# Two norms' sums and evictions reordered, and sparse attention run with its turns three steps and its values four steps behind its scores

### What does this kernel compute?

```python
def rmsnorm(x, g):
    xf = x.astype(jnp.float32)
    y = xf * lax.rsqrt(jnp.mean(xf * xf, axis=-1, keepdims=True) + EPS)
    return (y * g.astype(jnp.float32)).astype(x.dtype)

def swiglu_ffn(x, w_gu, w_down):
    gate, up = jnp.split(x @ w_gu, 2, axis=-1)
    return (jax.nn.silu(gate) * up) @ w_down

def nsa_mixer(xn, w_in, pe_k, k_w1, k_b1, k_w2, pe_v, v_w1, v_b1, v_w2, b_gate, w_out):
    ...
    kc = compress_blocks(kvh(kc), pe_k, k_w1, k_b1, k_w2)
    vc = compress_blocks(kvh(vc), pe_v, v_w1, v_b1, v_w2)
    ...
    gates = jax.nn.sigmoid(gates.reshape(bsz, s, g, r, NSA_BRANCHES) + b_gate.reshape(g, r, NSA_BRANCHES))
    def query_block(s0):
        ...
        p_cmp = masked_softmax(sc, cmp_end[None, :] <= t[:, None])
        o_cmp = jnp.einsum('bgrqn,bngd->bqgrd', p_cmp.astype(vc.dtype), vc)
        ...
        p_slc = masked_softmax(ss, sel_mask)
        o_slc = jnp.einsum('bgrqk,bgqkd->bqgrd', p_slc.astype(v_sel.dtype), v_sel)
        ...
        p_win = masked_softmax(sw, win_mask)
        o_win = jnp.einsum('bgrqk,bkgd->bqgrd', p_win.astype(v_win.dtype), v_win)
        out = gb[..., 0:1] * o_cmp + gb[..., 1:2] * o_slc + gb[..., 2:3] * o_win
```

### Which lines change?

In the first feed-forward layer the sum over the partitions moves behind the first half of the second group, and the wait for all four copies of the banks behind its second half; ScalarE makes one more high part ahead of the root. In the attention stage VectorE forms the low part of the gate weights before the norm's reduction, ScalarE instead of VectorE writes the position terms into `cmpX`, the mask constant is made later, the turn of the reciprocal moves from behind projection 6 to behind projection 7, and projections 8 and 9 go ahead of the gate product, which no longer waits for that turn's copy directly behind it. In the attention loop the turn moves from two to three steps behind the scores and the values from three to four; the turn of the compressed weights and its copy move into the products ahead of the loop.

```diff
             def group(i, loop=0):
                 gate_up(i, 0, loop)
+                if first and i == 1:
+                    pe.wait_ge(*self.kept.at(1))
+                    self.sums_pe(pe, 4)
                 gate_up(i, 1, loop)
+                if i == 1:
+                    pe.wait_ge(*self.kept.at(4))
                 if i:
                     down(i - 1, loop, i == 1, False)
...
             gate_up(0, 1, 0)
-            pe.wait_ge(*self.kept.at(1))
-            self.sums_pe(pe, 4)
+            if not first:
+                pe.wait_ge(*self.kept.at(1))
+                self.sums_pe(pe, 4)
...
-            pe.wait_ge(*self.kept.at(4))
             group(1)
...
                 if i == 0:
+                    if first:
+                        self.make_high(act, self.ahead(tile_b(i)))
                     self.root_act(act, 4)
-                    self.make_high(act, self.ahead(tile_b(i)))
+                    if not first:
+                        self.make_high(act, self.ahead(tile_b(i)))
...
-                if n == 6:
-                    self.columns_pe(pe, 4, turned_r)
+            self.columns_pe(pe, 4, turned_r)
+            project(8)
+            project(9)
             pe.wait_ge(*made_r.at(1))
             pe.wait_ge(*gsplit.at(2))
             for k in range(KD):
...
             last.then_inc(gsum.sem, 1)
-            project(8)
+            pe.wait_ge(*fd.at(5))
+            pe.wait_ge(*positions.at(2))
+            hidden(0)
             pe.wait_ge(*grows.at(1))
...
             last.then_inc(gturn.sem, 1)
-            project(9)
-            pe.wait_ge(*fd.at(5))
-            pe.wait_ge(*gsplit.at(4))
-            hidden(0)
...
-                             between={2: lambda: scores(0), 4: lambda: scores(1), 6: lambda: scores(2)})
+                             between={2: lambda: scores(0), 4: lambda: scores(1), 5: compressed_turn, 6: lambda: scores(2)})
...
-            for n in range(2, NS + 3):
-                if 3 <= n < NS:
+            for n in range(3, NS + 4):
+                if n < NS:
                     scores(n)
-                if 2 <= n < NS + 2:
-                    turn(n - 2)
-                if n >= 3:
-                    values(n - 3)
+                if n < NS + 3:
+                    turn(n - 3)
+                if n >= 4:
+                    values(n - 4)
...
             self.spread_act(act, gain)
+            act.wait_ge(*small.at(16 * 9))
+            s_.activation(gw_parts[0], gw, ACT.Copy).then_inc(gsplit.sem, 1)
             self.make_high(act, G + 2)
             self.banked_squares_act(act, sq)
-            act.wait_ge(*small.at(16 * 9))
-            s_.activation(gw_parts[0], gw, ACT.Copy).then_inc(gsplit.sem, 1)
             self.make_high(act, G + 3)
+            act.wait_ge(*z.at(6))
+            for i in range(2):
+                s_.activation(X[i][:, 4 * T:].rearrange("p (j s) -> p j s", s=2)[:, :, 0],
+                              pe_[:, 16 * i:16 * i + 16], ACT.Copy).then_inc(positions.sem, 1)
             self.root_act(act, 4)
...
             self.spread_dve(dve, gain)
+            dve.wait_ge(*gsplit.at(1))
+            v_.tensor_tensor(gw_parts[1], gw, gw_parts[0].bitcast(F32), ALU.subtract).then_inc(gsplit.sem, 1)
             self.keep_dve(dve, (0,))
             self.reduce_dve(dve, sq)
             self.keep_dve(dve, (1, 2, 3))
-            dve.wait_ge(*gsplit.at(1))
-            v_.tensor_tensor(gw_parts[1], gw, gw_parts[0].bitcast(F32), ALU.subtract).then_inc(gsplit.sem, 1)
-            dve.wait_ge(*z.at(6))
-            for i in range(2):
-                v_.tensor_copy(X[i][:, 4 * T:].rearrange("p (j s) -> p j s", s=2)[:, :, 0],
-                               pe_[:, 16 * i:16 * i + 16]).then_inc(gsplit.sem, 1)
-            v_.tensor_scalar(cneg, cm, -1.0, -NEG, ALU.add, ALU.mult).then_inc(gsplit.sem, 1)
             self.root_dve(dve)
...
-            for n in range(7):
+            for n in range(8):
                 unit(n)
             self.columns_dve(dve, 4, turned_r, made_r)
-            unit(7)
+            unit(8)
+            unit(9)
...
-                if n >= 2:
-                    dve.wait_ge(*stn.at(n - 1))
-                    if n >= 4:
-                        dve.wait_ge(*spv.at(n - 3))
-                    v_.tensor_copy(PT[n % 2][:, 1, :], ps[7][:, 0:384]).then_inc(spd.sem, 1)
+                if n >= 3:
+                    m = n - 3
+                    dve.wait_ge(*stn.at(m + 1))
+                    if m >= 2:
+                        dve.wait_ge(*spv.at(m - 1))
+                    v_.tensor_copy(PT[m % 2][:, 1, :], ps[7][:, 0:384]).then_inc(spd.sem, 1)
```

More of the change, by code:

```diff
@@ L1632, in nsa @@
             "at_o_high", "at_o_low")
+        positions, = self.counters("nsa_positions")
         gain = self.gains[:, 4, :]
@@ L1767, in scores, with compressed_turn @@
                 last.then_inc(sco.sem, 1)
+            def compressed_turn():
+                pe.wait_ge(*csum.at(1))
+                pe.wait_ge(*hready.at(2))
+                for a in range(2):
+                    for t in range(TT):
+                        last = nc.tensor.transpose(ps[7][:, (2 * a + t) * P:(2 * a + t + 1) * P],
+                                                   Sc[:, t, 8 * a:8 * a + 8, :].rearrange("p h n -> p (h n)"), self.ident)
+                last.then_inc(cpt.sem, 1)
             pe.wait_ge(*fd.at(18))
             self.moving_cols(pe, [ps[t][:, :] for t in range(TT)], G, 14, self.xT, vdone,
-                             between={2: lambda: scores(0), 4: lambda: scores(1), 6: lambda: scores(2)})
[L1772 to L1778, removed]
+                             between={2: lambda: scores(0), 4: lambda: scores(1), 5: compressed_turn, 6: lambda: scores(2)})
             self.flush(pe, vdone.at(2))
@@ L1823, in _ @@
             self.spread_act(act, gain)
+            act.wait_ge(*small.at(16 * 9))
+            s_.activation(gw_parts[0], gw, ACT.Copy).then_inc(gsplit.sem, 1)
             self.make_high(act, G + 2)
             self.banked_squares_act(act, sq)
-            act.wait_ge(*small.at(16 * 9))
-            s_.activation(gw_parts[0], gw, ACT.Copy).then_inc(gsplit.sem, 1)
             self.make_high(act, G + 3)
+            act.wait_ge(*z.at(6))
+            for i in range(2):
+                s_.activation(X[i][:, 4 * T:].rearrange("p (j s) -> p j s", s=2)[:, :, 0],
+                              pe_[:, 16 * i:16 * i + 16], ACT.Copy).then_inc(positions.sem, 1)
             self.root_act(act, 4)
             self.make_high(act, G + 4)
+            self.make_high(act, G + 7)
             g2 = gates.rearrange("p t h b -> p (t h b)")
@@ L1833, in _ @@
             s_.activation(grow, ps[4][0:48, 0:T], ACT.Copy).then_inc(grows.sem, 1)
-            act.wait_ge(*gated.at(1))
-            s_.activation(g2, g2, ACT.Sigmoid).then_inc(gated.sem, 1)
-            self.make_high(act, G + 7)
             self.make_high(act, G + 8)
@@ L1841, in rows @@
                 s_.activation(hrow[i], ps[5 + i][0:65, 0:256], ACT.Copy).then_inc(hrows.sem, 1)
+            rows(0)
+            act.wait_ge(*gated.at(1))
+            s_.activation(g2, g2, ACT.Sigmoid).then_inc(gated.sem, 1)
             def gelu(i):
@@ L1849, in gelu @@
                 ins.then_inc(hready.sem, 1)
-            rows(0)
             gelu(0)
@@ L1880, in exps @@
                 last.then_inc(sexp.sem, 1)
-            for n in range(3):
-                exps(n)
+            exps(0)
+            exps(1)
+            act.wait_ge(*cpt.at(1))
+            s_.activation(cPT.rearrange("p a t -> p (a t)"), ps[7][:, :], ACT.Copy).then_inc(cpte.sem, 1)
+            exps(2)
             act.wait_ge(*made_r.at(1))
@@ L1887, in _ @@
                 s_.activation(vv[:, t, :], ps[t][:, :], ACT.Copy, scale=self.rcol[:, t:t + 1]).then_inc(vready.sem, 1)
-            act.wait_ge(*cpt.at(1))
-            s_.activation(cPT.rearrange("p a t -> p (a t)"), ps[7][:, :], ACT.Copy).then_inc(cpte.sem, 1)
             def o_high(j):
@@ L1894, in o_high @@
                     s_.activation(self.xT[0][:, k, :], ps[j][:, (k % 2) * T:(k % 2 + 1) * T], ACT.Copy).then_inc(ohigh.sem, 1)
-            for n in range(NS + 2):
+            for n in range(3, NS + 3):
                 if n in (3, 8):
                     self.make_high(act, G + 16 + (n + 2) // 5)
-                if 3 <= n < NS:
+                if n < NS:
                     exps(n)
-                if n >= 2:
-                    act.wait_ge(*stn.at(n - 1))
-                    if n >= 4:
-                        act.wait_ge(*spv.at(n - 3))
-                    s_.activation(PT[n % 2][:, 0, :], ps[6][:, 0:384], ACT.Copy).then_inc(spa.sem, 1)
+                m = n - 3
+                act.wait_ge(*stn.at(m + 1))
+                if m >= 2:
+                    act.wait_ge(*spv.at(m - 1))
+                s_.activation(PT[m % 2][:, 0, :], ps[6][:, 0:384], ACT.Copy).then_inc(spa.sem, 1)
                 if n >= 8 and n % 4 == 0:
@@ L1944, in bias @@
```

(12 more changed lines are left out.)

### What does the profiler show before the change?

The page is one execution under the profiler, slowest core; times in us unless marked ns, Lnnn a source line. Parts: engine busy times, 40 slices in busy tenths (PEclk is TensorE's granted clock), DMA queues, the critical chain, the costliest instruction groups (busy, mean ns, idle before and its releaser), DMA issues.

```text
span 2141.7 us, 39502 instructions
## 1 busy us (share of the span) xinstructions
PE 2101.8 (98%) x15948; PEld 1971.4 (92%) x15948; DVE 889.6 (42%) x1923; ACT 1116.1 (52%) x1782; POOL 1653.3 (77%) x811
## 2 busy tenths in 40 slices
PE   8999999999999998999999999999999999999998
PEld 8999889999999886999978999999999998888886
DVE  5113633114112525311667314998677512222224
ACT  5554765335344346544655445555555455555555
POOL 5887667887888456888767476798767789999997
PEclk9999999999999999999999999999999999999999
DMA  7555666556555431555544355255444455655564
GB/s 294 190 192 197 256 236 256 196 196 249 195 196 183 158 151 60 193 189 190 185 165 157 138 179 225 89 190 168 148 139 148 143 181 191 204 194 192 194 197 148
DMA packets 77585, 393.70 MB, mean 184 GB/s; under 512 B 10748, under 2 KB 11900, under 8 KB 46848
## 3 DMA queue, kind: packets, MB, share of 16 engines
q1 hardware_dynamic: 77440, 391.70, 52.0%
HBM read 390.62 MB, written 1.05 MB: 183 GB/s over the span
## 4 chain that ended last, share of the span: by engine, by line
PE 65%; POOL 10%; DVE 4%; issue 4%; ACT 2%; DMA 1%; POOLq 0%; ACTq 0%; DVEq 0%
PE bank L480 19%; PE bank L481 19%; PE bank L482 19%; POOL ring_low L421 6%; POOL peerS_low L2664 4%; PE bank L2704 3%; PE bank L951 3%; ACT ring_high L407 1%; POOL nsa_SB L1663 0%; PE bank L1764 0%; DMA peerS_raw<-in_experts 0%; PE bank L1790 0%; PE bank L1807 0%; DVE nsa_SB L2022 0%; DVE mix_sq_sq L2426 0%
## 5 line engine op out<-in xcount | busy, mean ns | idle before, releaser
L421 POOL TENSOR_TENSOR ring_low<-ring_raw,ring_high 128x2048 fp32r<-128x2048 f32 x204 | 945.1, 4646 | 343.1 <-ACT ring_high L407 342.3
L2664 POOL TENSOR_TENSOR peerS_low<-peerS_raw,peerS_high 128x512 fp32r<-128x512 f32 x510 | 660.5, 1313 | 112.5 <-ACT peerS_high L2808 109.7
L480 PE MATMUL bank<-keep_xThigh,ring_high 128*128 128x256 f32 x2112 | 593.1, 281 | 4.5 <-DVE keep_x L546 1.0
L481 PE MATMUL bank<-keep_xTlow,ring_high 128*128 128x256 f32 x2112 | 587.4, 278 | 0.0
L482 PE MATMUL bank<-keep_xThigh,ring_low 128*128 128x256 f32 x2112 | 587.3, 278 | 0.0
L407 ACT ACTIVATE ring_high<-ring_raw 128x2048 fp32r<-128x2048 f32 x207 | 396.5, 1917 | 271.7 <-PE bank L482 238.3
L480 PEld LDWEIGHTS bank<-keep_xThigh,ring_high 128*128 128x128 f32 x2112 | 399.5, 189 | 13.6 <-issue 7.3
L2808 ACT ACTIVATE peerS_high<-peerS_raw 128x512 fp32r<-128x512 f32 x510 | 319.5, 627 | 173.1 <-PE bank L482 143.8
L481 PEld LDWEIGHTS bank<-keep_xTlow,ring_high 128*128 128x128 f32 x2112 | 398.9, 189 | 0.3
L482 PEld LDWEIGHTS bank<-keep_xThigh,ring_low 128*128 128x128 f32 x2112 | 399.0, 189 | 0.0
L480 PE MATMUL bank<-keep_xThigh,peerS_high 128*128 128x256 f32 x1024 | 290.6, 284 | 0.9 <-POOL peerS_low L2664 0.9
(11 more groups left out here) (549 smaller groups left out, 3565.2 us busy)
## 6 DMA issues: line engine op xcount, KB each, us to landing
ring_raw<-in_stream SPq DMA_DIRECT2D x237, 1024.0 KB, 4.8
peerS_raw<-in_experts SPq DMA_DIRECT2D x256, 512.0 KB, 4.0
start_x<-in_x SPq DMA_DIRECT2D x2, 512.0 KB, 4.3
ring_raw<-in_stream SPq DMA_DIRECT2D x4, 256.0 KB, 6.0
context_in<-in_ctx SPq DMA_DIRECT2D x1, 1024.0 KB
mix_band_band<-in_band SPq DMA_DIRECT2D x1, 1024.0 KB, 7.4
peerT_keys_keys<-in_stream SPq DMA_DIRECT2D x1, 1024.0 KB, 4.8
out<-keep_x SPq DMA_DIRECT2D x4, 256.0 KB, 2.2
```

Of the source, the lines that this page charges most:

```text
L421: self.nc.gpsimd.tensor_tensor(low_, self.raw_slot(n), high.bitcast(F32), ALU.subtract).then_inc(self.low_done.sem, 1)
L480: mm(out, sh, mh, start=start, stop=False)
L481: mm(out, sh, ml, start=False, stop=False)
L2664: g_.tensor_tensor(low[:, m % 2, cut], xraw[:, m % 3, cut], high[:, m % 2, cut].bitcast(F32), ALU.subtract).then_inc(made_low.sem, 1)
```

### How long did it take before?

| what | value |
|---|---|
| median time of three runs | 2144.82 us |
| profiled execution: its own time | 2143.5 us |
| profiled execution: its span | 2141.7 us |
| busy: TensorE | 2101.8 us (98%) |
| busy: GpSimd | 1653.3 us (77%) |
| busy: ScalarE | 1116.1 us (52%) |
| busy: VectorE | 889.6 us (42%) |
| TensorE waited in the first layer for the copies `keep_x` | 1.0 us |
| TensorE waited in the attention stage for `keep_R`, the reciprocal | 0.7 us |
| TensorE waited there for `nsa_cmpX`, a freed bank | 0.5 us |
| TensorE waited there for `nsa_cPT`, a copy on ScalarE | 1.5 us |
| TensorE in 802 to 847 us, the attention steps | 37.46 us busy of 45 |

### Faster or slower?

Run time stayed within half a per cent, down by 0.2%.

| kernel | median us | ratio to before (95%) |
|---|---|---|
| before | 2145.07 (12 runs, 2139.46 to 2147.77) | 1 |
| after | 2140.18 (12 runs, 2136.29 to 2143.16) | 0.998 (0.9972 to 0.9988) |

The account below looks back on a forecast made before the run. TensorE was taken to bound the kernel (2101.8 us busy of 2141.7). The terms summed as 2144.8 - 3.8 - 4.4 - 6.6 = 2130 us; allowing for new waits the forecast was 2131 us, range 2125 to 2139.

Parts of the forecast that it names:

- the deeper attention loop: Attention steps: a third step between scores and turn, with the compressed weights' earlier copy, gains 6.6 us together.
- with three steps it fits, and GpSimd sets the rate: Attention loop: the chain from scores to turn fits three steps, GpSimd takes 3.00 us a step; 3.3 us over twelve steps.
- the early compressed turn: Attention loop's start: most of the 1.5 us wait for the compressed weights' copy goes, counted within the 6.6 us.
- First layer: First feed-forward layer: waits and low clock of 5.6 us go, new waits take some back; 3.8 us gained.
- The two waits and the low clock: First layer: TensorE's waits of 2.9 us (reduction) and 1.0 us (copies), and about 1.7 us at clock 0.83, go.
- the new wait for a tile: First layer: the second group asks at once for a weight tile whose low part GpSimd finishes about 1.1 us later.
- the one for the first down product: First layer: the sum comes one half group later, so the first down product waits some 0.7 us for its input.
- Attention norm: Attention's norm: VectorE has nearly 8 us less ahead of the reciprocal, waits and low-clock loss shrink; 4.4 us gained.
- The waits of 2.4, 0.7 and 0.5 us: Attention's norm: these TensorE waits go, and with them most of the 1.6 us lost at a clock of 0.61.
- the freed bank: Attention's norm: projection 8 follows projection 7 in the same bank and waits about 0.8 us for VectorE to free it.
- The prediction's strongest way to the other side: Norms' waits return later; in the loop ScalarE's high parts and copies delay 0.2 us a step: near 2148 us; slower 0.02.

### Why was the prediction wrong?

The change was forecast at 2131 us by three terms and measured 2140.18 us, just above the range, which ended at 2139: faster, as forecast, but by 4.3 us instead of 14. **The main cause: the deeper attention loop, counted at 6.6 us of gain, gave none, because ScalarE's program order and not the distance between scores and turn set its rhythm.** Done alone, the loop's part made the kernel slower, 2150.17 us against 2145.82, ratio 1.0019 (1.0010 to 1.0028), some 4.1 us the wrong way; with the whole change and ScalarE's copy of the turned weights moved ahead of the next exponentials it took 2133.77 us, ratio 0.9944.

- *Attention loop, the step that failed.* The prediction read 6.55 us for two steps, saw TensorE's wait put down to GpSimd's scaled weights, and concluded that "with three steps it fits, and GpSimd sets the rate". The rhythm after the change is 6.56 us. It is a ring of scores, exponentials, copy of an earlier turn, next turn, values and the scores after next; the copy waits for exponentials of newer scores only because it stands behind them on ScalarE. A larger distance leaves each link where it is. With the copy moved ahead, the steps came every 3.00 us, as promised. That the chain from scores to turn is longer than two steps at GpSimd's rate was right: at the old distance, with the copy moved ahead, a pair of steps still takes 6.28 us and not 6.00. But it was the second hold, not the one that set the rhythm.

  The trace of the kernel before held both suspects. In it the turn at 835.80 follows ScalarE's copy by 0.10 us and the scaling that the profile names by 0.36. TensorE in before:

```profile
835.80 0.84 PE L1790 MATMUL bank<-keep_ident,nsa_SB 128*128 128x128 f32 x6 [1.16 <-POOL nsa_SB L1663]
```

  ScalarE in before, whose copy ends at 835.23 + 0.47 = 835.70:

```profile
835.23 0.47 ACT L1905 ACTIVATE nsa_PT<-bank 128x384 f32<-128x384 f32 x1
```

  The scaling had ended at 833.81 + 1.63 = 835.44. That the copy and not the scaling held this turn is shown by TensorE in the changed kernel with the old distance and the copy moved ahead, where only the scaling is left to wait for:

```profile
832.00 0.88 PE L1801 MATMUL bank<-keep_ident,nsa_SB 128*128 128x128 f32 x6 [0.77 <-POOL nsa_SB L1673]
```

  That scaling ended at 830.33 + 1.62 = 831.95, 0.05 us before the turn, so a turn need not lag 0.36 us behind a scaling. More distance can make the scaling earlier, but the turn still waits for the copy, which ended 0.26 us after it. The same holds the other way round: the copy moved at the old distance meets the scaling, and gained nothing that the times show (ratio 0.9974, and 0.9975 for the same kernel with the copy in its old place).

- *What the third step cost.* From the first maximum to the last values the loop took 58.93 us before, 57.74 with only the compressed weights' turn and copy moved ahead, 60.34 with the third step as well. So the early compressed turn gained 1.2 us, less than the 1.5 of its wait, and the third step cost 2.6: one more step to fill and empty, with two new waits of 2 us for ScalarE's copy. The first of them, 2.06 us, came where the copy stood behind two copies of the values' operand `nsa_vv`, a weight tile's high part and the exponentials of step 3, from 795.48 to 800.17 us on ScalarE. This cost rests on one trace of each, though two traces of the unchanged loop, before and with the attention norm's part alone, agree within 0.01 us (58.93 and 58.92); the times of the kernels with two and with three steps overlap.

- *First layer, forecast 3.8 us.* The two waits and the low clock went, the new wait for a tile was 1.10 us (1.1 forecast, though it was 0.33 to 1.23 in the five traces that have it) and the one for the first down product 0.31 (0.7 forecast), and that product started 3.2 us earlier. Alone this part measured 1.9 us, ratio 0.9991 (0.9982 to 1.0000), an interval that just reaches no gain; in its trace the layer ended 2.1 us earlier. The largest piece of what lacks was given back 23 us later: TensorE waited 0.71 us for a tile whose high part stood on ScalarE behind constants that waited 5.11 us for VectorE.

- *Attention norm, forecast 4.4 us.* Right, a little small: alone it measured 5.4 us, ratio 0.9975 (0.9965 to 0.9986). The waits of 2.4, 0.7 and 0.5 us went, the clock after them was 1.00 instead of 0.61, and the freed bank cost 0.73 us where 0.8 was forecast.

The parts add up within their intervals, each about 1 us wide to either side: -1.9 - 5.4 + 4.1 = -3.2 us, against -4.3 for the whole. About 3 us of the 4.1 went with a fallen clock, which the trace of the whole change does not show. The prediction's strongest way to the other side named ScalarE's copies as what could delay the turns, but priced it as a chance of 0.02 beyond the sum rather than as a second bound on the term of 6.6 us. The range was too narrow for a sum of which nearly half rested on one reading of one wait's name.

### What carries over to other kernels?

Before a pipeline is deepened, walk the ring once around in the trace, from an engine's work to its own next work, through each engine's program order as well as through the data, and check every wait against the end times of all that it may have waited for: here the one that had ended 0.10 us before was the holder, not the one that was named. Where two holds lie within 0.3 us, removing one brings no more than that in each round. Here the loop took 57.74 us with neither remedy, 60.34 with the third step alone, 58.37 with ScalarE's new order alone, and 54.65 with both. Time won early in a bound engine's stream reaches the end only if whoever feeds it later is not held by something else in its own queue.

### What did the runs show of the hardware that was not expected?

TensorE ran at two paces at the same granted clock of 1.00. In the first layer's loop the same products ran at different spacing from kernel to kernel; 100 to 150 us (length, busy of PE with the number of matmuls, then PEld, DVE, ACT and POOL, the clock, DMA share and GB/s), first the changed kernel:

```profile
100.00:150.00 50.00, 50.00 (x427) 50.00 (x426) 8.06 (x12) 24.31 (x19) 40.55 (x10) 1.00 0.52 187
```

then the changed kernel with ScalarE's copy ahead:

```profile
100.00:150.00 50.00, 50.00 (x444) 50.00 (x443) 8.06 (x12) 25.33 (x19) 42.50 (x10) 1.00 0.56 197
```

427 matmuls against 444 in 50 us without a wait of TensorE: one of 256 columns follows the other in 117.8 or in 113.4 ns. Over the 141 us of this loop that is 141 x 17/444 = 5.4 us, more than the whole change brought. The paces mix also where the change alters nothing; 1400 to 1450 us in the kernel before, then with the attention norm's part alone:

```profile
1400.00:1450.00 50.00, 50.00 (x442) 49.88 (x441) 49.21 (x175) 28.30 (x55) 49.92 (x38) 1.00 0.59 196
```

```profile
1400.00:1450.00 50.00, 50.00 (x427) 50.00 (x426) 49.10 (x148) 27.02 (x53) 48.70 (x37) 1.00 0.56 189
```

The changed kernel has 427 there too, from 1365 to 1462 us, which cost about 97 x 15/442 = 3.3 us more. So its profiled execution lost some 9 us to the pace in two stretches where that of the kernel before ran fast, and it is only 1.0 us shorter, while the medians lie 4.9 us apart: the ends of two single executions do not measure this change. In these long stretches the pace changed only where the stream was interrupted. Of the profiled executions, two of the five with the first layer's part had the slow pace in that layer's loop, none of the three without it; in both it begins at the new wait of 0.7 us at 57 us, but the same wait left three others at the fast pace, so whether it raises the chance stays open. The Trainium skill, "TensorE: Matmul & The Clock Gate", section "Wait — 56ns, not 53.3ns?", gives the spacing of back-to-back matmuls at the full clock as the columns over 2.4 GHz and some 2.5 ns more; that would be an estimated 109.2 ns here. Both measured paces are slower, in a stream where each matmul has its weight load (443 loads to 444 matmuls), so the measured ones decide.

A wait of 2 us had two outcomes. With the loop's part alone the granted clock fell behind each of the two (0.65 in 804 to 808 us, 0.78 in 846 to 850), with the whole change the same waits of 2.06 and 2.01 us left the granted clock at 1.00 and the values at 0.87 us. So the price of such waits is not a constant: 3.1 us of loop for the two in one profiled execution, none in the other. What decides between the two stays open.
